# The first FFN half of a hybrid decoder step as seven block products in place of eight

## Chip, cores and metric

The kernel runs on one core of a Trainium2 chip. Its time is device microseconds of one execution; lower is better. TensorE has two clock levels, 1.2 and 2.4 GHz; the profile shows the granted one as a share of the higher.

## The reference

One inference step of a two-layer decoder trunk: 1024 prompt tokens and 64 new tokens (8 sequences of 8) go together through layer 0 (retention) and layer 1 (attention over a cache), each followed by a gated convolutional FFN. The change touches the first half of that FFN, the up-projection, here cut to what it computes:

```python
def conv_ffn(a, w_up, cw, cb, w_down, buf):      # a (B, L, 1024), w_up (1024, 5632)
    u = a @ w_up
    ext = jnp.concatenate([buf, u], axis=1)      # two earlier rows per sequence
    c = cb
    for i in range(3):
        c = c + cw[i] * ext[:, i:i + L]
    gate, val = c[..., :2816], c[..., 2816:]
    y = (jax.nn.gelu(gate, approximate=True) * val) @ w_down
    return y, ext[:, L:]
```

## The kernel before, in words

The program runs its stages one after another; each is a block in which every engine has its own instruction list and waits on semaphores. Per layer the FFN has three: `mix_out` (attention output product, norms, and the turned input of the FFN, left in SBUF), `ffn_up` (the stage of the change) and `ffn_down`.

All products are made in three passes to keep float32 accuracy: an operand x is split into a rounded high part and the rest, x = hi + lo (ScalarE copies hi, VectorE subtracts to get lo), and w x is taken as hi lo + hi hi + lo hi. So one product costs three matmuls per tile.

`ffn_up` has `KF` = 22 rounds per layer, one per block f of 128 hidden channels, in a loop of two rounds a pass. In round f, TensorE (line 1699) multiplies two weight blocks (gate x = 0, value x = 1), each 1024 x 128, with the 1088 token columns: 8 pieces k of the contraction, three passes, three column spans of 364, 364 and 360, that is 144 matmuls. ScalarE splits the weights of round f + 1 (line 1621) and VectorE their low parts (line 1653) while TensorE works. When a product is done, ScalarE copies it out of PSUM (lines 1634 and 1636) into `up` (prompt) and `us` (new tokens); VectorE applies the three taps (lines 1671 and 1675); ScalarE takes GELU (line 1639); VectorE multiplies gate and value (line 1680); ScalarE and VectorE split y (lines 1642, 1683 and 1685). GpSimd copies the convolution state in and out (lines 1727, 1732 and 1734) and issues the two stores of y (line 1738), from two buffers in turn. SyncE loads the 1 MB of weights of a round (line 1605). The first two loads were made during `mix_out`; `ffn_down` reads y back from memory, so it begins once the stores have landed.

The order of the work is written out by hand: each engine's list is in program order, and an instruction that waits holds up all behind it on its engine. SyncE's list is the queue of its DMAs.

Of the kernel before, what the change touches and what calls it, by code (L numbers as in the profile page):

```python
# [64 lines left out]
TILE_ORDER = (*range(PT - 1), PT, PT - 1)  # L65
PAGE = 128
# [82 lines left out]

class Program:  # L150
# [466 lines left out]
def mix_out(g, a, w_raw, loaded, w, w_next, cat, x, post_gain, pre_gain, h_out, tiles):  # L617
# [25 lines left out]
    a_hi, a_lo = a  # L643
# [17 lines left out]
    def columns_of(i, j):  # L661
        return slice(j * HK, j * HK + HK), slice(tiles[i] * P, tiles[i] * P + P)

    with nc.Block(no_gpsimd_drain=True) as block:
# [30 lines left out]
        def _(act):  # L695
# [59 lines left out]
        def _(dve):  # L755
# [72 lines left out]
        def _(pe):  # L828
# [737 lines left out]
def ffn_up(g, a, w_raw, w_up, w_next, taps, state_in, y_out, state_out):  # L1566


    nc = g.nc
# [4 lines left out]
    w_hi, w_lo = g.sb("w_hi", [P, U, 2, KD * P], F32R), g.sb("w_lo", [P, U, 2, KD * P], F32R)  # L1574
# [3 lines left out]
    y = g.sb("y", [P, TOK])  # L1578
    y_parts = [g.sb("y_hi", [P, U, ROWS], F32R), g.sb("y_lo", [P, U, SEQ], F32R)]
# [15 lines left out]
    with nc.Block(no_gpsimd_drain=True) as block:
        @block.sync
        def _(sp):
# [3 lines left out]

            def body(i):
# [3 lines left out]
            with sp.Fori(1, steps) as i:  # L1606
                body(i)
            sp.wait_ge(lo_done, 2 * KF)
            for s, part in enumerate(w_next):
                sp.dma_start(down_weights(w_raw)[:, s], part).then_inc(next_in, 16)  # L1610
            sp.wait_ge(next_in, 16 * len(w_next))

        @block.scalar
        def _(act):
            act.wait_ge(zeroed, 1)

            def split(f, i, u):
                need(act, w_in[u], 16 * i)
                need(act, u_in, 2 * (f - U) + 2)
                for x in range(2):  # L1620
                    nc.scalar.activation(w_hi[:, u, x], raw[:, u, x], ACT.Copy).then_inc(hi_done, 1)

            def body(i):
                for u in range(U):
                    f = i * U + u
                    if not last_of(f, KF):
                        split(f + 1, i + u, 1 - u)
                    for x in range(2):
                        act.wait_ge(u_in, 2 * f + x + 1)
                        need(act, tap2, 4 * (f - 1) + 2 * x + 2)  # L1630
                        need(act, state_kept, 4 * (f - 1) + 2 * x + 2)
                        for j, (c0, cn) in enumerate(SPANS):
                            cn = min(cn, SEQ - c0)
                            nc.scalar.activation(up[:, x, CW - 1 + c0:CW - 1 + c0 + cn],  # L1634
                                                 g.ps[:, 3 * x + j, 0:cn], ACT.Copy).then_inc(u_copied, 1)
                        nc.scalar.activation(us[:, x, :, CW - 1:], g.ps[:, 3 * x + 2, cn:cn + NS].rearrange(  # L1636
                            "p (b t) -> p b t", b=DB), ACT.Copy).then_inc(u_copied, 1)
                    act.wait_ge(tap2, 4 * f + 2)
                    nc.scalar.activation(cp[:, 0], cp[:, 0], ACT.Gelu_apprx_tanh).then_inc(gelu_done, 1)
                    act.wait_ge(y_done, f + 1)  # L1640
                    need(act, y_stored[u], 32 * i)
                    nc.scalar.activation(y_parts[0][:, u, 0:TOK], y[:], ACT.Copy).then_inc(y_hi_done, 1)
            split(0, 0, 0)
            repeat_ahead(act, steps, body)

        @block.vector
        def _(dve):
            nc.vector.memset(up[:, :, 0:CW - 1], 0.0).then_inc(zeroed, 1)

            def split(f, u):  # L1650
                for x in range(2):
                    dve.wait_ge(hi_done, 2 * f + x + 1)
                    nc.vector.tensor_tensor(w_lo[:, u, x], raw[:, u, x], w_hi[:, u, x].bitcast(F32),  # L1653
                                            ALU.subtract).then_inc(lo_done, 1)

            def body(i):
                for u in range(U):
                    f = i * U + u
                    if not last_of(f, KF):
                        split(f + 1, 1 - u)  # L1660
                    for x in range(2):
                        ch = f + x * KF
                        tap = lambda j: tp[:, bass.ds(ch, 1), j]
                        dve.wait_ge(u_copied, 8 * f + 4 * x + 4)
                        dve.wait_ge(state_set, 2 * f + x + 1)
                        if x == 0:
                            need(dve, y_done, f)
                        parts = ((cp[:, x, 0:SEQ], lambda j: up[:, x, j:j + SEQ]),
                                 (sample(cp[:, x]), lambda j: us[:, x, :, j:j + DS]))
                        for out, src in parts:  # L1670
                            nc.vector.tensor_scalar(out, src(0), tap(0), tap(3), ALU.mult, ALU.add).then_inc(tap0, 1)  # L1671
# [1654 lines left out]
```

## Time and profile before

| | us |
|---|---|
| Median of 3 runs | 3387.91 (3386.83 to 3392.64) |
| The profiled execution | 3400.93 |
| its span, first to last instruction | 3399.2 |
| TensorE busy in it | 3095.7 (91%) |
| VectorE busy | 1324.8 (39%) |
| ScalarE busy | 998.7 (29%) |
| GpSimd busy | 334.1 (10%) |

The span is shown whole; the stage of the change is two stretches of it, from about 623 to 1172 us and from about 2566 to 3117 us. PE is TensorE's matmuls, PEld its weight loads, DVE VectorE, ACT ScalarE, POOL GpSimd, SP SyncE. A share of busy time is a mean over stages that are bound by different things.

### The profile page before, as it was taken

What the parts mean: (1) busy time and instruction counts of PE and PEld (TensorE: products, weight loads), DVE (VectorE), ACT (ScalarE), POOL (GpSimd) and SP (SyncE); (2) the same over time, 40 slices, a digit from 0 to 9 for tenths busy, and PEclk for the clock granted to TensorE, in tenths of its full rate; (3) what the DMA queues carried; (4) which work ended last, traced back from release to release, by engine and by line L of the source; (5) the groups of instructions that cost most, each with busy time, mean ns of one, the idle gap of its engine ahead of it and who ended that gap; (6) DMA issues with size and microseconds to landing.
All of it is one profiled execution on the core that took longest, in us unless ns stands there. A gap on an engine that the chain in (4) does not pass through costs nothing. (4 is left out here: it accounts for less than half of the span.)

```text
span 3399.2 us, 51900 instructions
## 1 busy us (share of the span) xinstructions
PE 3095.7 (91%) x19321; PEld 2572.3 (76%) x19321; DVE 1324.8 (39%) x2531; ACT 998.7 (29%) x2155; POOL 334.1 (10%) x719
## 2 busy tenths in 40 slices
PE   6998879899999799979888998997698999996998
PEld 5886667899999778868783444443488999996887
DVE  3202654455555402230323444443244554554022
ACT  4312443322222212131223444442333222222020
POOL 0110220011111100001000111112101111111000
PEclk9998769999999899989999999998899999998999
DMA  5214443222322457731229999899732222325575
GB/s 201 95 76 130 136 171 112 106 97 82 102 76 89 139 230 283 268 147 73 89 62 357 327 362 331 321 357 341 267 141 82 90 93 85 102 64 188 214 277 197
DMA packets 205944, 591.33 MB, mean 174 GB/s; under 512 B 40753, under 2 KB 71858, under 8 KB 188610
## 3 DMA queue, kind: packets, MB, share of 16 engines
q1 hardware_dynamic: 169194, 483.99, 39.0%
q0 software_dynamic: 28576, 80.51, 7.6%
q10 hardware_dynamic: 7992, 24.41, 1.8%
q8 instruction: 112, 1.84, 0.2%
q14 instruction: 70, 0.57, 0.0%
HBM read 482.11 MB, written 106.71 MB: 173 GB/s over the span
## 5 line engine op out<-in xcount | busy, mean ns | idle before, releaser
L1699 PE MATMUL ps<-a_lo,ffn_up_w_hi 128*128 128x364 f32 (+1 forms) x2112 | 467.8, 330 | 8.5 <-DVE ffn_up_w_lo L1653 8.5
L1699 PE MATMUL ps<-a_hi,ffn_up_w_lo 128*128 128x364 f32 (+1 forms) x2112 | 467.0, 330 | 0.0
L1699 PE MATMUL ps<-a_hi,ffn_up_w_hi 128*128 128x364 f32 (+1 forms) x2112 | 467.0, 330 | 0.0
L1699 PEld LDWEIGHTS ps<-a_lo,ffn_up_w_hi 128*128 128x128 f32 x2112 | 367.9, 189 | 9.3 <-DVE ffn_up_w_lo L1653 9.3
L1699 PEld LDWEIGHTS ps<-a_hi,ffn_up_w_hi 128*128 128x128 f32 x2112 | 367.6, 188 | 0.0
L1699 PEld LDWEIGHTS ps<-a_hi,ffn_up_w_lo 128*128 128x128 f32 x2112 | 367.5, 188 | 0.0
L1977 PE MATMUL ps<-ffn_down_w_hi,ffn_down_y_lo 128*128 128x512 f32 x704 | 279.1, 397 | 54.6 <-DMA ffn_down_y_lo<-y_lo 51.1
L1978 PE MATMUL ps<-ffn_down_w_hi,ffn_down_y_hi 128*128 128x512 f32 x792 | 311.6, 393 | 0.0
L1979 PE MATMUL ps<-ffn_down_w_lo,ffn_down_y_hi 128*128 128x512 f32 x792 | 311.3, 393 | 0.0
L1634 ACT ACTIVATE ffn_up_up<-ps 128x364 f32<-128x364 f32 (+1 forms) x264 | 101.2, 457 | 589.3 <-PE ps L1699 589.3
L1671 DVE TENSOR_SCALAR ffn_up_cp<-ffn_up_up,ffn_up_tp 128x1024 f32<-128x1024 f32 x88 | 71.5, 813 | 466.0 <-ACT ffn_up_us L1636 466.0
L576 PE MATMUL ps<-project_w_lo,a_hi 128*128 128x512 f32 x608 | 238.6, 392 | 0.0
L574 PE MATMUL ps<-project_w_hi,a_lo 128*128 128x512 f32 x544 | 215.7, 397 | 21.5 <-DVE project_w_lo L529 19.3
L1675 DVE SCALAR_TENSOR_TENSOR ffn_up_cp<-ffn_up_up,ffn_up_tp,ffn_up_cp 128x1024 f32<-128x1024 f32 x176 | 225.7, 1282 | 0.0
L575 PE MATMUL ps<-project_w_hi,a_hi 128*128 128x512 f32 x544 | 214.0, 393 | 0.0
L1977 PEld LDWEIGHTS ps<-ffn_down_w_hi,ffn_down_y_lo 128*128 128x128 f32 x704 | 134.2, 191 | 87.9 <-DMA ffn_down_y_lo<-y_lo 54.4
L1979 PEld LDWEIGHTS ps<-ffn_down_w_lo,ffn_down_y_hi 128*128 128x128 f32 x792 | 150.8, 190 | 32.1
L1978 PEld LDWEIGHTS ps<-ffn_down_w_hi,ffn_down_y_hi 128*128 128x128 f32 x792 | 150.8, 190 | 30.8
L574 PEld LDWEIGHTS ps<-project_w_hi,a_lo 128*128 128x128 f32 x544 | 103.7, 191 | 43.0 <-DVE project_w_lo L529 19.3
L576 PEld LDWEIGHTS ps<-project_w_lo,a_hi 128*128 128x128 f32 x608 | 115.5, 190 | 24.3
L2911 ACT ACTIVATE attend_b_p<-ps,attend_b_neg_max 128x256 f32<-128x256 f32 (+7 forms) x130 | 87.0, 670 | 151.2 <-DVE attend_b_neg_max L3002 117.6
L2801 PE MATMUL ps<-attend_b_kr,attend_b_qc 128*32 128x512 f32 x1024 | 129.2, 626 | 0.0
(341 smaller groups left out, 4562.5 us busy)
## 6 DMA issues: line engine op xcount, KB each, us to landing
attend_b_kr<-in_cache_kt SPq DMA_DIRECT2D x256, 384.0 KB, 5.6
attend_b_vr<-in_cache_v SPq DMA_DIRECT2D x256, 384.0 KB, 6.2
w_raw<-in_w_up SPq DMA_DIRECT2D x44, 1024.0 KB, 7.3
ffn_down_y_hi<-y_hi SPq DMA_DIRECT2D x30, 1408.0 KB, 6.2
ffn_down_y_lo<-y_lo SPq DMA_DIRECT2D x30, 1408.0 KB, 10.2
y_hi<-ffn_up_y_hi POOLq DMA_DIRECT2D x44, 576.0 KB, 4.3
y_lo<-ffn_up_y_lo POOLq DMA_DIRECT2D x44, 512.0 KB, 7.8
w_raw<-in_w_down SPq DMA_DIRECT2D x44, 512.0 KB, 6.1
```

The lines of the kernel that those rows point to most:

```text
L574: nc.tensor.matmul(o, al, w_hi[:, k], start=(k == 0), stop=False)
L575: nc.tensor.matmul(o, ah, w_hi[:, k], start=False, stop=False)
L576: last = nc.tensor.matmul(o, ah, w_lo[:, k], start=False, stop=(k == KD - 1))
L1634: nc.scalar.activation(up[:, x, CW - 1 + c0:CW - 1 + c0 + cn], g.ps[:, 3 * x + j, 0:cn], ACT.Copy).then_inc(u_copied, 1)
L1671: nc.vector.tensor_scalar(out, src(0), tap(0), tap(3), ALU.mult, ALU.add).then_inc(tap0, 1)
L1675: nc.vector.scalar_tensor_tensor(out=out, in0=src(j), scalar=tap(j), in1=out, op0=ALU.mult, op1=ALU.add).then_inc(done, 1)
L1699: last = nc.tensor.matmul(g.ps[:, 3 * x + j, 0:cn], w, m[:, k, c0:c0 + cn], start=(k == 0 and n == 0), stop=(k == KD - 1 and n == 2))
L1977: nc.tensor.matmul(o, yl, w_hi[:, k], start=(k == 0), stop=False)
L1978: nc.tensor.matmul(o, yh, w_hi[:, k], start=(t == PT and k == 0), stop=False)
L1979: last = nc.tensor.matmul(o, yh, w_lo[:, k], start=False, stop=(k == KF - 1))
L2801: last = nc.tensor.matmul(g.ps[rows_of(q), bank, :], qc[:, b, i], kr[:, slot * GP:slot * GP + GP, c], start=False, stop=(i >= G))
L2911: nc.scalar.activation(p[:, s, 0:w], scores_of(s)[:, 0:w], ACT.Exp, bias=neg_max[:, s:s + 1], accum_out=sums[:, n % 2, s:s + 1]).then_inc( ...
```

## The change

The 1024 x 256 weights of a round (gate and value columns, two halves of the contraction) and the 1024 x 1088 tokens (two halves of the contraction, two halves of the tokens) are taken as 2 x 2 blocks: A11, A12 (gate), A21, A22 (value) and B11 to B22, 544 columns each. The Strassen form (Winograd's) makes seven products of blocks and of sums of blocks: P1 = A11 B11, P2 = A12 B21, P3 = S4 B22, P4 = A22 T4, P5 = S1 T1, P6 = S2 T2, P7 = S3 T3, with S1 = A21 + A22, S2 = S1 - A11, S3 = A11 - A21, S4 = A12 - S2; T1 to T4 are such sums of the B blocks. Then c11 = P1 + P2, u2 = P1 + P6, u3 = u2 + P7, u4 = u2 + P5, c12 = u4 + P3, c21 = u3 + P4 (T4 carries the sign), c22 = u3 + P5. Each product is again split high and low.

- `mix_out` leaves B11, B21, B22 split and B11, B12 whole, in block order, in place of `a_hi` and `a_lo`.
- At the start of each layer's stage VectorE and GpSimd make T1 to T4 (2176 elements a row each), and both engines split them.
- In each round GpSimd makes S1 to S4 of the next round and u2, u3, u4; VectorE makes seven low parts, the four joins c11, c12, c21, c22 (PSUM plus SBUF, straight into `up` and `us`), the later two taps, the product and y's low part; ScalarE makes seven high parts, copies P1, P5, P6 and P7 out of PSUM, and takes the first tap.
- A round's taps, product and y run in the following round (e = f - 1 below).
- SyncE issues the stores of y, from one buffer in place of two; the load of f + 3 stands before the store of f.

The core of the diff, without most waits and guards:

```diff
+            def hi_n(i):
...
+                    for h in halves(i):
+                        src = turned_half(i, h, j)
+                        if j == 0:
+                            kept = (raw_1, raw_2)[h][:]
+                            last = nc.scalar.activation(columns_of(i, h, kept), src, ACT.Copy)
+                        if (h, j) in block_of:
+                            last = nc.scalar.activation(columns_of(i, h, b_hi[:, block_of[h, j]]), src, ACT.Copy)
...
 def ffn_up(g, a, w_raw, w_up, w_next, taps, state_in, y_out, state_out):
...
         @block.sync
...
+            def free(f):
+                for w in (A11, A12, A22, S4):
+                    sp.wait_ge(w_lo_done[w], f + 1)
+            def load(f, u):
+                free(f - U)
+                sp.dma_start(raw[:, u], at(w_up, f)).then_inc(w_in[u], 16)
+            def store(f):
+                for dst, part, done in zip(y_out, (y_hi, y_lo), (y_new_done, y_lo_done)):
+                    sp.wait_ge(done, f + 1)
...
             def body(i):
                 for u in range(U):
-                    need(sp, lo_done, 2 * (i * U + u - U + 1))
-                    sp.dma_start(raw[:, u], at(w_up, i * U + u)).then_inc(w_in[u], 16)
+                    load(i * U + u + 3, 1 - u)
+                    store(i * U + u)
...
         @block.scalar
...
+            def window(w, u):
+                f, e, v = w, w - 1, 1 - u
...
+                    first_tap(e, 1)
+                    first_tap(e, 0)
...
+                    copy(kept[:], both(P1)).then_inc(kept_1, 1)
+                    hi(S3, f, u)
+                    hi(A11, f + 1, v)
+                    hi(A22, f, u)
+                    hi(S4, f, u)
...
+                    nc.scalar.activation(cp[:, 0], cp[:, 0], ACT.Gelu_apprx_tanh).then_inc(gelu_done, 1)
...
+                    copy(u2[:], both(P6)).then_inc(kept_6, 1)
+                    hi(A12, f + 1, v)
...
+                    need(act, y_stored, 32 * e)
+                    copy(y_hi[:, 0:TOK], cp[:, 0]).then_inc(y_hi_done, 1)
...
+                    copy(u4[:], both(P5)).then_inc(kept_5, 1)
...
+                    copy(kept[:], both(P7)).then_inc(kept_7, 1)
+                    hi(S2, f + 1, v)
+                    hi(S1, f + 1, v)
...
         @block.vector
...
+            def lo(w, f, u):
...
+                if w in (S1, S2):
+                    dve.wait_ge(summed[S4], f + 1)
+                V.tensor_tensor(w_lo[:, w], whole(u, w), f32(w_hi[:, w]), ALU.subtract).then_inc(w_lo_done[w], 1)
...
+            def turns():
+                t1, t2, t3, t4 = T_sum
+                V.tensor_tensor(t1, t3, t4, ALU.subtract).then_inc(t_made[0], 1)
+                lo(A11, 0, 0)
+                lo(A12, 0, 0)
+                dve.wait_ge(b22_whole, 1)
...
+                V.tensor_tensor(t3, t2, t3, ALU.subtract).then_inc(t_made[2], 1)
...
+                V.tensor_tensor(t2, t2, t1, ALU.subtract).then_inc(t_made[1], 1)
+                lo(S2, 0, 0)
...
+                dve.wait_ge(b21_whole, 1)
+                V.tensor_tensor(t4, t4, t2, ALU.subtract).then_inc(t_made[3], 1)
...
+                for x in (1, 0, 2, 3):
+                    t_split(x)
...
+            def join(name, f, x, other, row, half):
...
+                V.tensor_tensor(up_half(row, half), prompt(acc[x]), prompt(other), ALU.add)
+                V.tensor_tensor(us_half(row, half), new(acc[x]), new(other), ALU.add).then_inc(c_done[name], 1)
...
+            def window(w, u):
...
+                    join("12", e, P3, u4, 0, 1)
+                    later_taps(e, 1)
+                    lo(S1, f, u)
+                    later_taps(e, 0)
+                    join("11", f, P2, kept, 0, 0)
+                    lo(S3, f, u)
+                    lo(A11, f + 1, v)
...
+                    V.tensor_tensor(cp[:, 0], cp[:, 0], cp[:, 1], ALU.mult).then_inc(y_done, 1)
+                    lo(A22, f, u)
+                    lo(S4, f, u)
+                    low_y(e)
+                    lo(A12, f + 1, v)
+                    join("22", f, P5, kept, 1, 1)
+                    join("21", f, P4, kept, 1, 0)
+                    lo(S2, f + 1, v)
...
         @block.tensor
...
+            def product(x, f, *free):
+                w = weight[x]
+                pe.wait_ge(w_lo_done[w], f + 1)
...
+                for k in range(KH):
...
+                    for n, (s, m) in enumerate(((wh, m_lo), (wh, m_hi), (wl, m_hi))):
+                        for j in range(2):
...
+            def window(f, u):
...
+                product(P1, f, (kept_7, f))
+                product(P2, f, (c_done["21"], f))
+                product(P6, f, (c_done["12"], f))
+                product(P5, f, (c_done["22"], f), (kept_5, f))
+                product(P7, f, (kept_1, f + 1))
+                product(P4, f, (c_done["11"], f + 1))
+                product(P3, f, (kept_6, f + 1))
...
         @block.gpsimd
...
+            def put(f, x):
...
+                need(pool, tap2[x], f)
...
+            def window(w, u):
...
+                    keep(e, 1)
+                    keep(e, 0)
...
+                    for x in (1, 0):
+                        put(f, x)
+                    join(u2_done, f, u2, kept, kept_6, kept_1)
+                    join(u4_done, f, u4, u2, kept_5, u2_done)
+                    sums(f + 1, v, (S1, S2))
+                    join(u3_done, f, kept, u2, kept_7, u2_done)
+                    sums(f + 1, v, (S3, S4))
...
+            G.tensor_tensor(t2, f32(b_hi[:, 2]), f32(b_lo[:, 2]), ALU.add).then_inc(b22_whole, 1)
+            sums(0, 0, (S1, S2, S3, S4))
+            pool.wait_ge(t_made[0], 1)
+            G.tensor_tensor(t4, f32(b_hi[:, 1]), f32(b_lo[:, 1]), ALU.add).then_inc(b21_whole, 1)
...
-                    for dst, part in zip(y_out, y_parts):
-                        pool.dma_start(at(dst.rearrange("t p k c -> k p t c"), f), part[:, u].bitcast(F32).rearrange(
```

## Rows read from the trace of the kernel before

**Rows 1.** Windows view. Columns: stretch, its length, busy PE, PEld, DVE, ACT, POOL, clock, DMA, GB/s

```profile
800.00:900.00 100.00, 100.00 (x602) 100.00 (x601) 53.30 (x73) 27.99 (x50) 12.75 (x32) 1.00 0.27 87
...
2700.00:2800.00 100.00, 100.00 (x602) 100.00 (x601) 54.04 (x71) 28.31 (x52) 14.88 (x36) 1.00 0.28 88
```

**Rows 2.** The page's groups by line, ScalarE's copies out of PSUM

```profile
L1634 ACT ACTIVATE ffn_up_up<-ps 128x364 f32<-128x364 f32 (+1 forms) x264 | 101.2, 457 | 589.3 <-PE ps L1699 589.3
```

**Rows 3.** Timeline of TensorE in the stage. Columns: start, length, engine, line

```profile
804.34 0.66 PE L1699 MATMUL ps<-a_hi,ffn_up_w_hi 128*128 128x364 f32 x3
804.84 0.66 PE L1699 MATMUL ps<-a_hi,ffn_up_w_lo 128*128 128x364 f32 x3
```

**Rows 4.** Timeline of TensorE in another stage, 320 and 384 columns

```profile
1655.24 0.31 PE L2133 MATMUL ps<-a_lo,queries_w_hi 128*128 128x320 f32 x1
...
1655.68 0.31 PE L2133 MATMUL ps<-a_lo,queries_w_hi 128*128 128x320 f32 x1
...
1660.11 0.33 PE L2133 MATMUL ps<-a_lo,queries_w_hi 128*128 128x384 f32 x1
...
1660.63 0.33 PE L2133 MATMUL ps<-a_lo,queries_w_hi 128*128 128x384 f32 x1
```

**Rows 5.** VectorE: timelines in the stage and the next one, then groups by line

```profile
809.45 1.29 DVE L1675 SCALAR_TENSOR_TENSOR ffn_up_cp<-ffn_up_up,ffn_up_tp,ffn_up_cp 128x1024 f32<-128x1024 f32 x1
810.65 0.28 DVE L1675 SCALAR_TENSOR_TENSOR ffn_up_cp<-ffn_up_us,ffn_up_tp,ffn_up_cp 128x64 f32<-128x64 f32 x1
810.88 1.28 DVE L1675 SCALAR_TENSOR_TENSOR ffn_up_cp<-ffn_up_up,ffn_up_tp,ffn_up_cp 128x1024 f32<-128x1024 f32 x1
...
623.83 4.63 DVE L1653 TENSOR_TENSOR ffn_up_w_lo<-w_raw,ffn_up_w_hi 128x1024 fp32r<-128x1024 f32 x4 [1.12 <-ACT ffn_up_w_hi L1621]
...
1173.26 1.90 DVE L1913 TENSOR_TENSOR ffn_down_w_lo<-w_raw,ffn_down_w_hi 128x512 fp32r<-128x512 f32 x3 [0.70 <-ACT ffn_down_w_hi L1844]
...
L1680 DVE TENSOR_TENSOR ffn_up_y<-ffn_up_cp 128x1088 f32<-128x1088 f32 x44 | 56.9, 1293 | 4.0
...
L808 DVE TENSOR_TENSOR a_lo<-ps,a_hi 128x512 fp32r<-128x512 f32 x36 | 23.3, 681 | 4.3 <-ACT a_hi L734 4.3
```

**Rows 6.** ScalarE, groups by line in the stage

```profile
L1621 ACT ACTIVATE ffn_up_w_hi<-w_raw 128x1024 fp32r<-128x1024 f32 x88 | 87.4, 1043 | 2.5 <-DVE ffn_up_up L1648 2.5
...
L1639 ACT ACTIVATE ffn_up_cp<-ffn_up_cp 128x1088 f32<-128x1088 f32 x44 | 50.0, 1136 | 0.0
L1642 ACT ACTIVATE ffn_up_y_hi<-ffn_up_y 128x1088 fp32r<-128x1088 f32 x44 | 49.0, 1114 | 200.6 <-DVE ffn_up_y L1680 200.6
```

**Rows 7.** GpSimd, two memsets elsewhere, then its small copy (min, median, max)

```profile
L2641 POOL MEMSET attend_b_qc<- 128x2048 f32 x1 | 1.8, 1805 | 111.2 <-POOLq L2057 111.2
...
L2644 POOL MEMSET attend_b_qm<- 128x512 f32 x1 | 0.5, 526 | 0.0
...
L1727 POOL COPY ffn_up_us<-ffn_up_s_in x88: 201/210/1202, 626.0 to 3087.2; 128x16 f32 x80, 128x16 f32<-128x16 f32 x8
```

**Rows 8.** Timeline of VectorE and GpSimd at the stage's start

```profile
626.11 1.22 DVE L1653 TENSOR_TENSOR ffn_up_w_lo<-w_raw,ffn_up_w_hi 128x1024 fp32r<-128x1024 f32 x1
626.19 1.20 POOL L1727 COPY ffn_up_us<-ffn_up_s_in 128x16 f32<-128x16 f32 x1
```

**Rows 9.** Timelines at the ends of layer 0's stage

```profile
622.58 0.33 SPq L1598 DMA_DIRECT2D ffn_up_tp<-in_taps  x1
...
1154.34 0.66 PE L1699 MATMUL ps<-a_hi,ffn_up_w_lo 128*128 128x364 f32 x3
...
1164.74 0.99 POOL L1738 DMA_DIRECT2D y_hi<-ffn_up_y_hi  x1 [7.41 <-DVE ffn_up_y_lo L1685]
...
1172.42 0.33 SPq L1820 DMA_DIRECT2D ffn_down_y_hi<-y_hi  x1
```

**Rows 10.** DMA issues by line: KB each, median us to landing

```profile
w_raw<-in_w_up SPq DMA_DIRECT2D x44, 1024.0 KB, 7.3
...
y_lo<-ffn_up_y_lo POOLq DMA_DIRECT2D x44, 512.0 KB, 7.8
```

More of the change, by code:

```diff
@@ L147, in bc, with sbuf_twice @@
     return a.broadcast_to(shape)
+def sbuf_twice(nc, mem, name, shape):
+    with nc.sbuf_tensor(f"{name}_whole", shape, F32) as whole:
+        pass
+    return mem.enter_context(nc.sbuf_tensor(name, shape, F32R)), whole
 class Program:
@@ new lines, in ffn_up, with weights, whole, there @@
+    sample = lambda x: x[:, SEQ:TOK].rearrange("p (b t) -> p b t", b=DB)
+    def weights(u, w):
+        x, kh = {A11: (0, 0), A12: (0, 1), A22: (1, 1), S4: (1, 0)}[w]
+        return raw[:, u, x, kh * KH * P:(kh + 1) * KH * P]
+    def whole(u, w):
+        return w_sum[:, w] if w in (S1, S2, S3) else weights(u, w)
+    def there(f):
+        return not isinstance(f, int) or 0 <= f < KF
+    def windows(eng, body):
+        body(0, 0)
+        body(1, 1)
+        with eng.Fori(1, steps - 1) as i:
+            for u in range(U):
+                body(i * U + u, u)
+        for w in range(KF - 2, KF + 1):
+            body(w, w % U)
@@ L1643, in _, with hi @@
-            split(0, 0, 0)
-            repeat_ahead(act, steps, body)
+            copy = lambda out, x: nc.scalar.activation(out, x, ACT.Copy)
+            def hi(w, f, u):
+                if not there(f):
+                    return
+                if w in summed:
+                    act.wait_ge(summed[w], f + 1)
+                else:
+                    need(act, w_in[u], 16 * (f // U) if isinstance(f, int) else 8 * (f - u))
+                need(act, p_done[product_of[w]], f)
+                copy(w_hi[:, w], whole(u, w)).then_inc(w_hi_done[w], 1)
@@ new lines, in t_split, with first_tap @@
+            def t_split(x):
+                act.wait_ge(t_made[x], 1)
+                copy(T_hi[x], T_sum[x]).then_inc(t_hi_done[x], 1)
+            def first_tap(f, x):
+                for h in ("11", "12") if x == 0 else ("21", "22"):
+                    act.wait_ge(c_done[h], f + 1)
+                act.wait_ge(state_set[x], f + 1)
+                need(act, y_lo_done if x == 0 else y_done, f)
+                for out, src in parts(x):
+                    last = nc.scalar.activation(out, src(0), ACT.Identity, scale=tap(f, x, 0), bias=tap(f, x, 3))
+                last.then_inc(tap0[x], 1)
@@ L1646, in _ @@
+            act.wait_ge(zeroed, 1)
+            hi(A11, 0, 0)
+            hi(A12, 0, 0)
+            hi(S2, 0, 0)
+            hi(S1, 0, 0)
+            for x in (1, 0, 2, 3):
+                t_split(x)
+            windows(act, window)
         @block.vector
         def _(dve):
[L1648 to L1654, printed above, removed]
@@ L1688, in _ @@
             dve.wait_ge(zeroed, 1)
             dve.wait_ge(tables_in, 32)
[L1690 removed]
+            turns()
+            windows(dve, window)
         @block.tensor
         def _(pe):
[L1694 to L1701 removed]
@@ new lines, in join @@
+            def join(name, f, out, other, *ready):
+                for sem in ready:
+                    pool.wait_ge(sem, f + 1)
+                G.tensor_tensor(out[:], out[:], other[:], ALU.add).then_inc(name, 1)
+            def window(w, u):
+                f, e, v = w, w - 1, 1 - u
+                if there(e):
+                    keep(e, 1)
+                    keep(e, 0)
+                if there(f):
+                    for x in (1, 0):
[5 more added lines that the diff above has]
+                    sums(f + 1, v, (S3, S4))
@@ L1743, in _ @@
             state_stored.wait_all(pool, 16)
-            for u in range(U):
-                y_stored[u].wait_all(pool, 32 * steps)
     g.close()
```

317 lines of the change are left out of this document (198 added, 119 removed).

## The prediction

> **What bounds the kernel now.** I read the stretches of the windows view first, because the change touches one stage that runs once per layer. The reader is to see that in 100 us of that stage, in either layer, TensorE is busy for all 100 us at full granted clock with 602 matmuls, VectorE for 53 to 54, ScalarE for 28, GpSimd for 13 to 15 [rows 1]. Then the groups by line: ScalarE's copies out of PSUM sat idle for 589.3 us until TensorE was done [rows 2]. So the stage is bound by TensorE. It has 22 rounds per layer (one per hidden block f) of 144 matmuls; at 100/602 us each a round lasts 23.9 us. The timeline agrees: three matmuls of 364, 364 and 360 columns every 0.50 us [rows 3]. Layer 0's stage runs from 622.58 to the end of its last matmul at 1154.34 + 0.66 = 1155.0, that is 532.4 us, and after another 17.4 us of tail the next stage starts at 1172.42 [rows 9]. I take layer 1 as the same.
>
> **TensorE after the change.** Seven products of half size, each 4 x 3 x 2 matmuls of 272 columns: 168 per round. That width is not in the trace. At 320 columns the spacing is (1655.68 - 1655.24)/3 = 0.1467 us, at 384 it is (1660.63 - 1660.11)/3 = 0.1733 us, so 0.00042 us per column [rows 4]; 272 columns give 0.1267 us and a round 21.3 us. Below: columns alone, 272 x 0.00042 = 0.113 us (19.0 us a round). Above: the 320-column spacing itself (24.6 us). I take 21.3, since the line through two measured widths is close by. If TensorE stayed the bound, 44 rounds would give back 44 x 2.6 = 115 us.
>
> **VectorE and ScalarE.** VectorE's instructions are priced by their spacing in a full queue [rows 5]. Four 1024-element subtractions take 4.63 us in all and one alone 1.22, so 1.14 each; three of 512 take 1.90, with 0.69 for the last, so 0.61. A convolution tap (1024 + 64 elements) takes 810.88 - 809.45 = 1.43. The gate product is 1.29 - 0.08 = 1.21. A join, PSUM plus SBUF, 512 + 64 elements, is 0.68 - 0.08 + 0.21 = 0.81 (0.08 is 1.22 less 1.14, 0.21 is 1.43 less 1.22). A round now has seven low parts (4.27), four taps (5.72), four joins (3.24), the product (1.21) and y's low part (1.14 + 0.21): 15.8 us, under 21.3. Two taps moved to ScalarE; its round is seven 512-copies at about half of 1.04, four PSUM copies of 544 at about as much, two taps at 1.2, GELU and y's high part at 1.14 and 1.11 [rows 6]: some 10.5 us, hidden.
>
> **GpSimd, the unknown.** It loses its two store issues, about 1 us each [rows 9], and gets seven two-input sums: four of 512 elements, three of 544. No such instruction is in the trace. A memset has one stream and costs (1.805 - 0.525)/1536 = 0.00083 us per element and 0.10 fixed [rows 7]. One pass is the lower end (0.53 and 0.55; sum S = 3.75 us a round); a sum has three streams, and three passes one after another are the upper end (1.38 and 1.46; S = 9.9). I take two and a half, between streams that overlap in part and streams that don't, 1.17 and 1.23: S = 4 x 1.17 + 3 x 1.23 = 8.4. By itself that too fits under 21.3.
>
> But the two engines do not run freely beside each other. A GpSimd copy of 16 elements normally takes 0.21 us, but the one that began at 626.19, just behind a VectorE subtraction with both inputs in SBUF (626.11 to 627.33), took 1.20 us and ended with it [rows 7, 8]. I take it that the hold goes both ways. The Trainium skill says just that on its page "SBUF — State Buffer", section "Who interferes with whom": a VectorE instruction with two SBUF inputs and a GpSimd instruction that reads SBUF exclude each other for the whole instruction, whichever begins first. The trace agrees for VectorE first; no run here shows the other order.
>
> So I walk one round along VectorE's queue. GpSimd's first instruction there, the state copy, waits for both taps of the round before, and its sums queue behind it. Until then VectorE does one join, two taps, a low part and two taps: 0.81 + 2.86 + 0.61 + 2.86 = 7.14 us. From there GpSimd has its seven sums, and VectorE five low parts, the product and y's low part, 3.05 + 1.21 + 1.35 = 5.61, all with two SBUF inputs, so they add up: 5.61 + 8.37 + 0.4 for the small copies. The other three joins read PSUM and lie beside the sums. VectorE's last instruction, the low part of S2 of the next round, waits for GpSimd's last sum, and the next join is queued behind it: 0.61. Six hand-overs between instructions that wait for each other, put at 0.1 us (the copy of rows 8 ended 0.06 us after its hold): 0.6. Round = 14.36 + S = 22.7 us: the VectorE and GpSimd pair, not TensorE, is late. With one or two passes it is 18.1 or 21.2, so TensorE's 21.3 rules; with three it is 24.3.
>
> By the page "GPSIMD Engine Reference" of the Trainium skill, section "3.1 Elementwise", a GpSimd tensor_tensor of 2048 elements takes 4497 ns; estimated from that page in proportion, S would be 8.1, the round 22.4 and the time below about 3363 us.
>
> **Once per layer.** Before TensorE's fourth product can start, four operand sums and four splits of 2176 elements must be through VectorE (8 x 2.42, the 1024-row scaled), with four low parts (2.4), and two such sums and four weight sums through GpSimd (2 x 4.63 + 4.7 at two and a half passes). Held against each other: 21.8 + 14.0 + 0.4 to start = 36.2 us, then four products of 3.04: round one ends at 48.4 us. The tail: last join, ScalarE's tap, two taps, GELU, product, high and low part, 0.81 + 1.25 + 2.86 + 1.14 + 1.29 + 1.11 + 1.45 and six hand-overs = 10.5, then SyncE's store, 0.4 + about 7.8 to land [rows 10] = 18.7 against 17.4; between -2 and +1.3, I take +1. The attention output stage only gets a few more ScalarE copies in mid-stage, under matmuls: 0.
>
> **Queues.** SyncE issues load(f+3) before store(f), and each load also waits behind the store before it. Load(f+1) goes out when the low part of S4(f-1) is done, two thirds through that round, and lands 7.3 us later [rows 10], about as the next round begins; ScalarE first needs it some 4 us in. Cost 0; without that cover, at most 7.3 us less what is left of the round. The old y buffers were two deep, the new ones one: ScalarE waits for the store of the round before, which has half a round to land.
>
> **Sum.** A layer: 48.4 + 21 x 22.73 = 525.7 against 532.4, +1 for the tail: -5.7 us. Two layers: -11.4, so 3389.5 in place of 3400.93 of the profiled execution; that one lies 0.38% over the median of the runs, so 3376 beside 3387.91. This is close to the edge: at a round of 23.0 us (S = 8.64, 0.04 us more per sum) nothing is left.
>
> **Rivals.** (A) TensorE stays the bound. That needs GpSimd sums of two passes or less, or a hold that does not stop VectorE. With two passes round one is 2 x 3.73 + 4 x 0.95 = 11.3, with 21.8, 0.4 and 12.2: 45.7; a layer 45.7 + 21 x 21.3 = 493.0, two layers -77, 3311 at the median's level. Without any hold, the chain through t4 (13.9 us of GpSimd, then 5 x 2.42 + 0.61) ends round one at 38.8, and it is 3298. For it: neither engine alone needs 16 us. Against it: rows 8. (B) Slower: the sums take longer than 1.23 us on the mean, so the round passes 23.0 us and TensorE waits in every round for the low parts of S1 and S3. At three passes: round one 51.0, 21 x 24.26, two layers +58, 3446. For it: the sum has no slack, and every wait that I left out adds. Against it: the memset streams at one element per 0.83 ns, so three bare passes leave no overlap at all. (C) The narrower matmul costs as much as 320 columns: round 24.6, that is 48.4 + 21 x 24.6, two layers +66, 3453. Against it: the spacing follows the columns exactly between 320 and 384.
>
> **Chances.** The forecast 0.35 (its own range 3350 to 3392), A 0.26, B 0.34, C 0.05. A measurement of this kernel can tell 0.2% (6.8 us) from no change. Faster: 0.26 from A and 0.27 of the forecast, 0.53. Within: 0.07 of the forecast and 0.04 of B's lower end, 0.11. Slower: 0.36. The range runs from A with no hold, 3300, to three passes, 3446; beyond it lie C and what of B adds more waits.
>
> **What would show it.** In the windows view of the changed kernel, TensorE at full busy time in rounds of 21.3 us would be A; gaps ahead of the fifth and fourth products, behind VectorE's low parts of S3 and S1, the forecast or B, by a round of 22.7 or over 23. The hold shows as 512-element low parts well over 0.69 us and GpSimd sums of uneven length. The GpSimd group means decide S. Layer 0's fourth product should start about 36 us after the stage. The prediction is wrong if VectorE's instructions keep their durations beside the sums.

## The result and the profile after

The changed kernel takes 3432.74 us (median of 4 runs, 3429.49 to 3436.02) against 3387.37 for the kernel before (4 runs, 3386.61 to 3392.64): ratio 1.0124, 95% interval 1.0105 to 1.0142. It is slower by 45 us; I had forecast 3376, 12 us faster. Its profiled execution took 3436.02 us.

The stage is measured here from its first DMA to the next stage's first load of y, both in SyncE's timeline (the stores of y are on L1715, the next stage's weights on L1728):

```profile
622.24 0.33 SPq L1700 DMA_DIRECT2D ffn_up_tp<-in_taps  x1
...
1157.04 1.78 SPq L1728 DMA_DIRECT2D w_raw<-in_w_down  x4
1158.87 0.58 SPq L1715 DMA_DIRECT2D y_hi<-ffn_up_y_hi  x1
1159.49 2.10 SPq L1715 DMA_DIRECT2D y_lo<-ffn_up_y_lo  x1
...
1192.07 0.35 SPq L2065 DMA_DIRECT2D ffn_down_y_hi<-y_hi  x1
```

That is 569.8 us for layer 0 against 549.8 before [rows 9], and 570.0 against 550.8 for layer 1 (2581.89 to 3151.90; before 2566.04 to 3116.86). So the two stages are 39 us longer in the two profiled executions, which lie 35 us apart (3436.02 and 3400.93): the loss is in the stage. The windows view of the changed kernel, same columns as [rows 1]:

```profile
800.00:900.00 100.00, 92.90 (x713) 89.78 (x712) 77.17 (x110) 46.85 (x71) 53.13 (x54) 1.00 0.31 87
2700.00:2800.00 100.00, 93.42 (x718) 90.43 (x717) 76.07 (x114) 47.66 (x72) 54.51 (x58) 1.00 0.32 92
```

TensorE is no longer full: some 716 matmuls in 100 us make a round of 168 about 23.5 us long. TensorE takes the products in the order P1, P2, P6, P5, P7, P4, P3, so the fourth product of a round is P5 (the expectations also call it the fifth, by its name). Its timeline shows, in layer 0: the wait ahead of P5 in round one; P7 of rounds one and two; in a middle round the waits ahead of P7 (behind the low part of S3) and P4 (behind that of A22); P7 of the next round; and the end:

```profile
658.42 0.82 PE L1911 MATMUL ps<-ffn_up_t_lo,ffn_up_w_hi 128*128 128x272 f32 x2 [3.20 <-DVE ffn_up_w_lo L1817]
...
662.92 0.41 PE L1911 MATMUL ps<-b_raw,ffn_up_w_hi 128*128 128x272 f32 x2
...
683.97 0.41 PE L1911 MATMUL ps<-b_raw,ffn_up_w_hi 128*128 128x272 f32 x2
...
822.97 0.52 PE L1911 MATMUL ps<-b_raw,ffn_up_w_hi 128*128 128x272 f32 x2 [1.33 <-DVE ffn_up_w_lo L1817]
...
826.54 0.52 PE L1911 MATMUL ps<-b_raw,ffn_up_w_hi 128*128 128x272 f32 x2 [0.29 <-DVE ffn_up_w_lo L1817]
...
846.76 0.52 PE L1911 MATMUL ps<-b_raw,ffn_up_w_hi 128*128 128x272 f32 x2 [1.46 <-DVE ffn_up_w_lo L1817]
...
1162.32 0.41 PE L1911 MATMUL ps<-b_hi,ffn_up_w_lo 128*128 128x272 f32 x2
```

From P7 to P7 the first two rounds take 21.05 us each, without a wait; the next one takes 23.2, and from then on they take 23.5 to 23.8 (here 846.76 - 822.97 = 23.79).

Layer 0 beside the prediction. Round two's first product begins at 671.95, the last matmul ends at 1162.73.

| part of the stage | predicted | measured | difference |
|---|---|---|---|
| fourth product starts after | 36.2 | 36.2 | 0 |
| round one ends after | 48.4 | 49.7 | +1.3 |
| 21 rounds | 477.3 (22.73 each) | 490.8 (mean 23.37) | +13.5 |
| tail, last matmul to next stage | 18.4 | 29.3 | +10.9 |
| sum | 544.1 | 569.8 | +25.7 |

**A round.** GpSimd's seven sums of one round, and VectorE's instructions beside them:

```profile
823.06 1.67 POOL L1965 TENSOR_TENSOR ffn_up_u<-ffn_up_u,ffn_up_kept 128x544 f32<-128x544 f32 x1 [1.36 <-ACT ffn_up_u L1736]
827.70 2.03 POOL L1965 TENSOR_TENSOR ffn_up_u<-ffn_up_u 128x544 f32<-128x544 f32 x1 [2.96 <-ACT ffn_up_u L1736]
829.69 1.73 POOL L1946 TENSOR_TENSOR ffn_up_w_lo_whole<-w_raw 128x512 f32<-128x512 f32 x1
831.50 1.28 POOL L1946 TENSOR_TENSOR ffn_up_w_lo_whole<-ffn_up_w_lo_whole,w_raw 128x512 f32<-128x512 f32 x1
832.74 1.36 POOL L1965 TENSOR_TENSOR ffn_up_kept<-ffn_up_kept,ffn_up_u 128x544 f32<-128x544 f32 x1
834.06 1.30 POOL L1946 TENSOR_TENSOR ffn_up_w_lo_whole<-w_raw 128x512 f32<-128x512 f32 x1
835.44 1.29 POOL L1946 TENSOR_TENSOR w_raw<-w_raw,ffn_up_w_lo_whole 128x512 f32<-128x512 f32 x1
```
```profile
823.43 2.45 DVE L1880 TENSOR_TENSOR ffn_up_cp<-ffn_up_cp 128x1088 f32<-128x1088 f32 x1
...
827.28 1.22 DVE L1860 TENSOR_TENSOR ffn_up_y_lo<-ffn_up_cp,ffn_up_y_hi 128x1024 fp32r<-128x1024 f32 x1
828.42 1.86 DVE L1817 TENSOR_TENSOR ffn_up_w_lo<-w_raw,ffn_up_w_hi 128x512 fp32r<-128x512 f32 x1
834.13 0.69 DVE L1845 TENSOR_TENSOR ffn_up_up<-ps,ffn_up_kept 128x512 f32<-128x512 f32 x1 [3.85 <-POOL ffn_up_kept L1965]
```

The hold is there in both directions. GpSimd first: the gate product, 1.29 us before [rows 5], began at 823.43 under the u2 join (823.06 to 824.73) and took 2.45. VectorE first: the u4 join began at 827.70 under y's low part, which ran to 828.50, and took 2.03, of which 1.23 lie behind that end. (That is the order that no run showed when I cited the Trainium skill, "SBUF — State Buffer", section "Who interferes with whom"; the trace agrees.) A sum that nothing disturbs takes 1.28 to 1.30 us at 512 elements and 1.36 at 544: S = 4 x 1.29 + 3 x 1.36 = 9.2 us, or 8.9 by the spacing in the queue (1.24 and 1.32). I had taken 8.4.

**The tail.** TensorE waits for the next stage's y, once for 20.7 us before and for 33.1 now (view of its waits in 1140:1200, in total, times, longest; first of the kernel before):

```profile
PE ps L1977 <- DMA ffn_down_y_lo<-y_lo: 24.3, 2, 20.7
```
```profile
PE ps L2222 <- DMA ffn_down_y_lo<-y_lo: 33.1, 1, 33.1
```

The cause is to be seen in SyncE's rows above and ScalarE's here:

```profile
1168.30 1.11 ACT L1736 ACTIVATE ffn_up_y_hi<-ffn_up_cp 128x1088 fp32r<-128x1088 f32 x1 [14.85 <-DMA y_lo<-ffn_up_y_lo]
1169.32 0.61 ACT L1736 ACTIVATE ffn_up_u<-ps 128x544 f32<-128x544 f32 x1
```

VectorE has y of block KF-3 ready at 1135.6 (its low part runs from 1134.42 for 1.22 us), but SyncE stands at the wait for the last weights until 1157.04, issues four loads of the next stage's weights, and only then the store. It lands at 1168.3; ScalarE, whose single y buffer it frees, has the copy of P5 queued behind, and with it the last round's joins.

### The profile page after: what moved, and what is told of

Its sections match the earlier page's. It is cut to its first block and busy times, and to the rows that moved or that the text cites. A ratio compares the mean times of both kernels' runs of the same rounds, so it can differ in the third digit from the quotient of the medians.

```text
span 3434.4 us, 56030 instructions
## 1 busy us (share of the span) xinstructions
PE 3005.1 (87%) x20377; PEld 2458.4 (72%) x20377; DVE 1609.8 (47%) x2937; ACT 1222.4 (36%) x2397; POOL 783.8 (23%) x943
## 5 line engine op out<-in xcount | busy, mean ns | idle before, releaser
L1911 PE MATMUL ps<-ffn_up_t_hi,ffn_up_w_lo 128*128 128x272 f32 x1408 | 293.9, 291 | 0.0
L1911 PE MATMUL ps<-ffn_up_t_hi,ffn_up_w_hi 128*128 128x272 f32 x1408 | 293.6, 290 | 0.0
L1911 PE MATMUL ps<-b_lo,ffn_up_w_hi 128*128 128x272 f32 x1056 | 223.2, 293 | 21.1 <-DVE ffn_up_w_lo L1817 21.1
L1852 DVE SCALAR_TENSOR_TENSOR ffn_up_cp<-ffn_up_up,ffn_up_tp,ffn_up_cp 128x1024 f32<-128x1024 f32 x176 | 225.3, 1280 | 14.7 <-DVE ffn_up_cp L1852 12.3
L1911 PEld LDWEIGHTS ps<-ffn_up_t_hi,ffn_up_w_hi 128*128 128x128 f32 x1408 | 224.6, 191 | 0.0
L1911 PEld LDWEIGHTS ps<-ffn_up_t_hi,ffn_up_w_lo 128*128 128x128 f32 x1408 | 222.9, 191 | 0.0
L1911 PE MATMUL ps<-b_hi,ffn_up_w_lo 128*128 128x272 f32 x1056 | 219.9, 290 | 0.0
L1911 PE MATMUL ps<-b_hi,ffn_up_w_hi 128*128 128x272 f32 x1056 | 219.3, 289 | 0.0
L1911 PE MATMUL ps<-b_raw,ffn_up_w_hi 128*128 128x272 f32 x704 | 153.7, 300 | 62.4 <-DVE ffn_up_w_lo L1817 62.4
L1911 PEld LDWEIGHTS ps<-b_lo,ffn_up_w_hi 128*128 128x128 f32 x1056 | 167.1, 190 | 26.2 <-DVE ffn_up_w_lo L1817 21.9
L1817 DVE TENSOR_TENSOR ffn_up_w_lo<-w_raw,ffn_up_w_hi 128x512 fp32r<-128x512 f32 x176 | 171.7, 997 | 0.0
## 6 DMA issues: line engine op xcount, KB each, us to landing
ffn_down_y_lo<-y_lo SPq DMA_DIRECT2D x30, 1408.0 KB, 10.3
```

The source lines that it names most:

```text
L1817: V.tensor_tensor(w_lo[:, w], whole(u, w), f32(w_hi[:, w]), ALU.subtract).then_inc(w_lo_done[w], 1)
L1852: last = V.scalar_tensor_tensor(out=out, in0=src(j), scalar=tap(f, x, j), in1=out, op0=ALU.mult, op1=ALU.add)
L1911: last = nc.tensor.matmul(acc[x][:, j, 0:TC], s, m[:, k, j * TC:j * TC + TC], start=(k == 0 and n == 0), stop=(k == KH - 1 and n == 2))
```

## Experiments

The runs of the kernel before that lay beside them scattered more than the first ones (3379 to 3401 us), so the ratio to them decides, and with it the stage's length in the trace. A round is taken from P7 to P7 in layer 0: the mean of the 21 rounds, then the level of the late ones (from the twelfth on, without the last three). For e9 it is taken from VectorE's gate product to the next; by that the kernel before has 24.0 too.

| run | median us | ratio, 95% interval | stage, layers 0 / 1 | round, mean / late |
|---|---|---|---|---|
| the change | 3432.7 | 1.0124 [1.0105, 1.0142] | 569.8 / 570.0 | 23.4 / 23.7 |
| e1_tail | 3401.9 | 1.0045 [1.0017, 1.0072] | 557.4 / 555.7 | 23.4 / 23.7 |
| e2_act_order | 3422.0 | 1.0098 [1.0077, 1.0119] | 566.0 / 564.4 | 23.2 / 23.5 |
| e3_vjoin | 3379.8 | 0.9970 [0.9952, 0.9989] | 545.5 / 545.6 | 22.4 / 22.6 |
| e4_start | 3422.1 | 1.0102 [1.0074, 1.0130] | 565.8 / 564.7 | 23.3 / 23.6 |
| e5_all_vector | 3327.2 | 0.9808 [0.9783, 0.9833] | 518.2 / 519.5 | 21.15 / 21.3 |
| e6_memset | 3317.3 | 0.9783 [0.9767, 0.9800] | 512.3 / 514.0 | 21.05 / 21.05 |
| e7_all | 3291.4 | 0.9704 [0.9686, 0.9722] | 500.2 / 500.3 | 21.15 / 21.3 |
| e8_half_joins | 3358.7 | 0.9920 [0.9889, 0.9950] | 534.0 / 532.5 | 21.7 / 21.9 |
| e9_before_sync | 3386.3 | 0.9984 [0.9964, 1.0003] | 547.4 / 547.1 | 24.0 / 24.0 |

**e1_tail: the last stores ahead of the last wait.**

```diff
             store(KF - 4)
+            store(KF - 3)
+            store(KF - 2)
             free(KF - 1)
...
-            for f in range(KF - 3, KF):
-                store(f)
+            store(KF - 1)
```

> The last part of the stage. In the changed kernel TensorE waits 33.1 us between layer 0's last block product and the next stage (20.7 before), where the prediction had one us more than before. Theory: it is SyncE's order. The store of block KF-3 is ready at 1135.6 us but stands behind the wait for the last weights (1157.0), and then goes out behind four loads; ScalarE's next copy of y waits for it until 1168.3, with the copies of the fifth and seventh product queued behind it. Here the stores of KF-3 and KF-2 go out ahead of that wait: TensorE's wait falls to about 22 us, 11 us less per layer, 3411 us (3406 to 3417); the rounds stay at 23.4 us. Rival: the tail is the bare chain from the last product to the landing of the last store: no change, 3430 to 3436.

In SyncE's timeline the store of KF-2 now goes out at 1151, ahead of the four loads, and that of KF-3 a round earlier:

```profile
614.61 0.33 SPq L1700 DMA_DIRECT2D ffn_up_tp<-in_taps  x1
...
1151.01 0.37 SPq L1715 DMA_DIRECT2D y_hi<-ffn_up_y_hi  x1
1153.33 0.37 SPq L1715 DMA_DIRECT2D y_lo<-ffn_up_y_lo  x1
1153.86 2.67 SPq L1730 DMA_DIRECT2D w_raw<-in_w_down  x4
...
1171.99 0.35 SPq L2066 DMA_DIRECT2D ffn_down_y_hi<-y_hi  x1
```

The stage is 12.4 and 14.3 us shorter, TensorE's wait 20.4 us, and the ratio fell by 0.8% (27 us) with the round unchanged. The theory holds, and its price was a little higher than I expected (3402 is 4 us under my range). From the last matmul to the next stage it is now 16.6 us (1155.44 to 1171.99).

**e9_before_sync: that part of the change alone, in the kernel before.** GpSimd's two store issues go, SyncE gets load f+3, store f, and the same end as in the change.

```diff
                 for u in range(U):
...
+                    load(i * U + u + 3, 1 - u)
+                    store(i * U + u, u)
...
-                    for dst, part in zip(y_out, y_parts):
-                        pool.dma_start(at(dst.rearrange("t p k c -> k p t c"), f), part[:, u].bitcast(F32).rearrange(
```

> One part of the change alone: the kernel before, with its stores of y issued by SyncE in the changed kernel's order (load f+3, store f; the last three stores behind the next stage's weights). Theory (a store on SyncE costs nothing by itself; what cost 12 us per layer in the changed kernel was that the wait for its last weights came late and that y is one buffer deep): here the wait for the last weights ends a round earlier, at about 1119 us, and y is two deep, so no change, 3383 to 3395 us. Rival (SyncE's stores land late behind its loads wherever they stand): each layer's tail is longer by several us, 3400 us or more.

No change that can be told (0.9964 to 1.0003; in the trace the stages are 2.4 and 3.7 us shorter). Stores on SyncE cost nothing by themselves. This kernel differs from the change both in the end of its wait for the last weights (1115.58, where the change has 1157.04) and in the depth of y, so no run tells whether one of the two alone makes the same order cost 12 us a layer.

**e2_act_order: is the round a chain of hand-overs?** ScalarE's copy of P5 moves ahead of its copy of y.

```diff
...
+                    copy(u4[:], both(P5)).then_inc(kept_5, 1)
                 if there(e):
                     act.wait_ge(y_done, e + 1)
                     need(act, y_stored, 32 * e)
                     copy(y_hi[:, 0:TOK], cp[:, 0]).then_inc(y_hi_done, 1)
...
-                    copy(u4[:], both(P5)).then_inc(kept_5, 1)
```

> The round of 23.4 us. ScalarE's copy of the fifth product, for which GpSimd's u4 join waits, stands behind ScalarE's copy of y, which waits for VectorE's product; here it goes ahead of that copy. Theory (the prediction's: GpSimd sums and VectorE instructions with two SBUF inputs exclude each other, so that their times add up, 14.4 + S with S 9.2 us in place of 8.4): the order is no matter, rounds stay at 23.2 to 23.6 us, 3425 to 3440 us. Rival (a chain of hand-overs: product, y copy, u4 copy, then GpSimd's queue u4, S1, S2, u3, S3, S4): GpSimd's queue begins 3 to 4 us earlier, the round falls to 21.4 to 22.4 us, 3345 to 3390 us.

```profile
800.00:900.00 100.00, 92.37 (x723) 90.63 (x722) 94.16 (x115) 48.72 (x75) 57.97 (x57) 1.00 0.32 97
```

The round is 23.2 us on the mean and 23.5 late, 0.2 less than in the change. VectorE's idle time went: its busy share rose from 77 to 94, its low parts from `w_raw` took 1519 ns on the mean in place of 974 (700:1100), and the stage gained 4 to 6 us. So most of the waits had turned into holds. The hand-over chain is out as the cause, the sum of both engines' times stands. The time is 3 us under my lower bound, and by the ratios alone the gain on the change is not clear of noise.

**e8_half_joins: the slope on GpSimd's time.**

```diff
-                G.tensor_tensor(out[:], out[:], other[:], ALU.add).then_inc(name, 1)
+                G.tensor_tensor(out[:, 0], out[:, 0], other[:, 0], ALU.add).then_inc(name, 1)
```

> Leaves out half of the three joins u2, u3, u4 (272 of 544 columns) in the changed kernel, nothing else changed: the slope of the round on GpSimd's time. A half join should take some 0.72 us against 1.35, so S = 9.2 - 1.9 = 7.3 us. Theory (round = 14.4 + S down to TensorE's bound): 21.7 us, with TensorE's own small waits 21.5 to 22.0, 3365 us (3350 to 3385). Rival (the round is set by something other than the sums' length): 23.0 us or more, over 3415 us.

```profile
800.00:900.00 100.00, 97.09 (x767) 96.00 (x766) 75.94 (x117) 50.03 (x76) 50.53 (x59) 1.00 0.35 100
```

An undisturbed half join takes 0.77 us, so S = 4 x 1.29 + 3 x 0.77 = 7.5 and 14.36 + S = 21.8; the late rounds take 21.9. With the change's 14.36 + 9.2 = 23.6 against 23.7, the form of the prediction holds at two values of S.

**e3_vjoin: the joins where the products lie.** VectorE adds P6, P5, P7 straight out of PSUM; ScalarE's three copies and GpSimd's three joins go.

```diff
+            def u_join(f, out, x, other, done, *ready):
...
+                V.tensor_tensor(out[:], both(x), other[:], ALU.add).then_inc(done, 1)
...
+                    u_join(f, u2, P6, kept, u2_done)
...
+                    u_join(f, u4, P5, u2, u4_done, u2_done)
+                    u_join(f, kept, P7, u2, u3_done, u2_done, c_done["11"])
...
-                    join(u2_done, f, u2, kept, kept_6, kept_1)
-                    join(u4_done, f, u4, u2, kept_5, u2_done)
-                    join(u3_done, f, kept, u2, kept_7, u2_done)
```

> The three joins u2, u3, u4 by VectorE, which reads the products where they lie in PSUM; ScalarE's copies of the fifth, sixth and seventh product go, GpSimd keeps the four weight sums. Theory: S falls from 9.2 to 5.1 us and the waits of GpSimd on ScalarE's copies go; the exclusive time is 14.4 + 5.1 = 19.5 us, with three joins of some 0.75 us 21.7 at the most, so TensorE's 21.3 us is the bound or nearly: rounds 21.3 to 21.8, 3353 us (3340 to 3370). Rival 1: VectorE, with three more joins in its queue, is what the round waits for: 23 us or more, not under 3410 us. Rival 2: start and tail, not the rounds, hold the loss: the rounds shorten by under 0.5 us, 3410 to 3430.

Half right: faster than before, but the round is 22.4 us, not 21.3 to 21.8, VectorE is busy for 94% of it, and the time is 10 us over my range. Its rows, and the last two of the four sums that are left:

```profile
837.31 1.90 DVE L1877 TENSOR_TENSOR ffn_up_cp<-ffn_up_cp 128x1088 f32<-128x1088 f32 x1
839.13 3.46 DVE L1807 TENSOR_TENSOR ffn_up_w_lo<-w_raw,ffn_up_w_hi 128x512 fp32r<-128x512 f32 x2
842.51 1.30 DVE L1854 TENSOR_TENSOR ffn_up_y_hi<-ffn_up_cp,ffn_up_y_hi 128x64 fp32r<-128x64 f32 x1
```
```profile
840.31 1.73 POOL L1945 TENSOR_TENSOR ffn_up_w_lo_whole<-w_raw 128x512 f32<-128x512 f32 x1
842.12 1.62 POOL L1945 TENSOR_TENSOR w_raw<-w_raw,ffn_up_w_lo_whole 128x512 f32<-128x512 f32 x1
```

Two low parts take 3.46 us in place of 1.28 and a 64-element subtraction 1.30 in place of 0.23. I had let the joins lie beside the sums, but the sums met the low parts instead: with all of it in one queue, VectorE's 15.8 + 2.2 and the sums' 5.1 are 23.1 us, and the 21.7 was too low. e5 and e6 tell whether that is the hold or just a full queue.

**e5_all_vector: no sum on GpSimd.** On top of e3, the four weight sums go to VectorE.

```diff
+                    sums(f + 1, v, (S1, S2))
                     u_join(f, kept, P7, u2, u3_done, u2_done, c_done["11"])
+                    sums(f + 1, v, (S3, S4))
...
-                    G.tensor_tensor(out, m, n, op).then_inc(summed[x], 1)
+                    V.tensor_tensor(out, m, n, op).then_inc(summed[x], 1)
```

> The joins on VectorE from PSUM as in the run before with a round of 22.4 us, and now the four weight sums on VectorE too: GpSimd keeps its small copies alone. Theory (GpSimd's sums cost VectorE, whose queue was busy for 94.5% there, their own time, because either holds the other): the 5.1 us of GpSimd sums that VectorE waits out become 4 x 0.61 = 2.4 us of its own, VectorE's round 15.8 + 2.2 + 2.4 = 20.4 us and some waits, so TensorE's 21.3 rules: rounds 21.3 to 21.7, 3340 us (3325 to 3355). Rival (no hold, VectorE's queue by itself was full at 22.4 us): 2.4 us more in every round, 24 to 25 us, over 3440 us.

```profile
800.00:900.00 100.00, 100.00 (x801) 100.00 (x800) 93.56 (x156) 45.30 (x67) 7.24 (x28) 1.00 0.37 108
```

With more work of its own VectorE is no busier (93.6%), and TensorE is full in this stretch, as in the first eleven rounds: 21.05 us each. From then on a round takes 21.3 (P7 to P7 here 21.27):

```profile
947.87 0.52 PE L1930 MATMUL ps<-b_raw,ffn_up_w_hi 128*128 128x272 f32 x2
...
969.14 0.52 PE L1930 MATMUL ps<-b_raw,ffn_up_w_hi 128*128 128x272 f32 x2
```

VectorE repeats its gate product every 21.3 us from the first rounds on: its queue, with small waits of its own, is now the longer of the two by 0.25 us, and TensorE, late after round one, takes eleven rounds to catch up with it. Taking the sums over gained 1.6% on e3, so the rival is out.

**e6_memset: GpSimd busy without reading.** On top of e3, each weight sum is cut to two columns and a constant written over the rest.

```diff
-                    G.tensor_tensor(out, m, n, op).then_inc(summed[x], 1)
+                    G.tensor_tensor(out[:, 0:2], m[:, 0:2], n[:, 0:2], op)
+                    G.memset(out[:, 2:], 0.5).then_inc(summed[x], 1)
```

> Leaves out the four weight sums (all but two columns of each): in the kernel with the joins on VectorE, GpSimd writes a constant in their place, a 512-column memset that reads nothing. Theory (what costs VectorE time is GpSimd's reading beside an instruction with two SBUF inputs): low parts stay at 0.68 and the product at 1.3 us beside the memsets, the round falls from 22.4 to TensorE's 21.3 to 21.6 us, 3340 us (3330 to 3355). Rival 1 (VectorE's queue alone fills 22.4 us): no change, 3375 to 3385. Rival 2 (any GpSimd instruction holds): VectorE's instructions are still lengthened, by up to 0.5 us per memset, round 21.8 to 22.3.

VectorE's group of low parts from w_raw (mean ns behind the busy time), in 700:1100, first of e3, then of e6, and rows of GpSimd and VectorE in e6:

```profile
L1807 DVE TENSOR_TENSOR ffn_up_w_lo<-w_raw,ffn_up_w_hi 128x512 fp32r<-128x512 f32 x72 | 86.9, 1226 | 0.0
```
```profile
L1807 DVE TENSOR_TENSOR ffn_up_w_lo<-w_raw,ffn_up_w_hi 128x512 fp32r<-128x512 f32 x74 | 49.0, 683 | 0.0
```
```profile
823.04 0.52 POOL L1946 MEMSET ffn_up_w_lo_whole<- 128x510 f32 x1
...
845.12 0.88 POOL L1945 TENSOR_TENSOR ffn_up_w_lo_whole<-ffn_up_w_lo_whole,w_raw 128x2 f32<-128x2 f32 x1
```
```profile
822.37 1.28 DVE L1807 TENSOR_TENSOR ffn_up_w_lo<-w_raw,ffn_up_w_hi 128x512 fp32r<-128x512 f32 x2
...
844.73 1.22 DVE L1856 TENSOR_TENSOR ffn_up_y_lo<-ffn_up_cp,ffn_up_y_hi 128x1024 fp32r<-128x1024 f32 x1
```

1226 ns against 683: the extra was the hold, not the queue. TensorE is full in every round (21.05 us), and the time is 13 us under the range expected. The memset keeps its 0.52 us beside a low part, and the two low parts their 1.28 together; the two-column sum, which reads, is held to 0.88 us by y's low part.

**e4_start: the start alone, in the change.**

```diff
+                V.tensor_tensor(t2, f32(b_hi[:, 2]), f32(b_lo[:, 2]), ALU.add).then_inc(b22_whole, 1)
...
+            turns()
             dve.wait_ge(tables_in, 32)
-            turns()
...
-            G.tensor_tensor(t2, f32(b_hi[:, 2]), f32(b_lo[:, 2]), ALU.add).then_inc(b22_whole, 1)
```

The second rebuilt block moves in the same way.

> The start of the stage: the two blocks that GpSimd rebuilds from high and low part (4.77 and 6.99 us there) are rebuilt by VectorE, which no longer waits for the tables first. Theory (the two engines exclude each other, so what counts is the sum of both): 4.8 us of VectorE take the place of 9.5 us of GpSimd, the fourth product starts 31.5 us after the stage in place of 36.2, 4.7 us per layer, 3423 us (3419 to 3428). Rival (each engine by itself, VectorE's queue is the path): VectorE has 4.8 us more to do, the fourth product starts at 38 to 41 us, 3437 to 3443 us.

The fourth product starts 31.9 us after the stage (611.54 to 643.43), and the stage is 4.0 and 5.4 us shorter; the ratio is 0.2% lower, which is not clear of noise. The edit also takes away VectorE's wait for the tables (3.5 us in the change), but by each engine alone that would leave 36.2 - 3.5 + 4.8 = 37.5 us, so the rival is out all the same. Giving VectorE more work made the start shorter, as the sum of both engines' times asks.

**e7_all: all of it.** e5 with e1's order of stores, the rebuilt blocks on VectorE, and P5 ahead of P6 in round one (the block sums of the start are reordered to suit).

> Joins and weight sums on VectorE, SyncE's stores of KF-3 and KF-2 ahead of the wait for the last weights, and at the start the rebuilt blocks on VectorE with the fifth product ahead of the sixth in round one. Theory (rounds, start and tail add up): 3340 for the rounds, 27 us less as the order of stores alone gave, 10 us less at the start: 3303 us (3285 to 3320). Rival: what the tail and the start gave is in part the same time as the rounds' (a later TensorE hides them): 3320 to 3345.

```profile
618.07 0.33 SPq L1700 DMA_DIRECT2D ffn_up_tp<-in_taps  x1
...
1118.30 0.35 SPq L2067 DMA_DIRECT2D ffn_down_y_hi<-y_hi  x1
```

The stage is 500.2 us, 50 us a layer under the kernel before; the time 3291 us is 0.9686 to 0.9722 of it. The three parts add up nearly: 518.2 in e5, less 12.4 of e1 and 4.0 of e4, would be 501.8. Each by itself came out otherwise, though. Against e5 the start gave 7.7 us (P7 of round one begins 30.4 us after the stage in place of 38.1; P5 ahead of P6 is part of that) and the tail 10.3 (16.4 in place of 26.8).

## Why the prediction was wrong

- TensorE's round, 21.3 us, was right and a little high: 21.05 wherever nothing holds it up, as in every round of e6. A matmul of 272 columns takes 0.125 us there, where the line through 320 and 384 columns gave 0.127, so rival C is out.
- The mechanism of the round was right, rival A is out: both engines' times add up, and the form 14.36 + S gives 23.6 and 21.8 us where the late rounds took 23.7 and 21.9. That it fits so closely is in part luck. The join c11, which I had laid beside the sums, stands ahead of them while GpSimd is idle (821.53 to 822.32, 0.8 us), and GpSimd's small copies, 0.4 us in the form, lengthened nothing of VectorE's in that round. And TensorE waits behind S3 and A22, not behind S3 and S1 as I wrote.
- The size of S was wrong, and that is the first step that failed: "two and a half" passes, 1.17 and 1.23 us, measured 1.29 and 1.36. It moved the round from 22.7 to 23.4 on the mean, over the break-even of 23.0 that I had named; 13.5 us a layer. (The late rounds, 23.7, would have cost more; the two rounds at 21.05 ahead of them gave some back, a term that the sum did not have.) This is rival B's price, and by itself would have made the kernel some 16 us slower. The estimate in proportion from the Trainium skill, "GPSIMD Engine Reference", section "3.1 Elementwise" (S = 8.1), missed in the same way: its rate per element agrees with the trace's long sum, 4.77 us for 2176 elements, but a short sum costs more than in proportion.
- The start, 36.2 us, was right, but to the tenth by luck: with the measured sums its GpSimd part is 2 x 4.77 + 4 x 1.29 = 14.7 us, not 14.0. Round one then ended 1.3 us late because TensorE, after standing idle (11.0 us ahead of its third product, 3.2 ahead of its fourth), ran its pairs of matmuls every 0.45 us in place of 0.25 until 661.3. The granted clock was 0.57 in 658:662, mostly the lower of its two levels, and 1.00 in 662:672; I had no term for that.
- The tail is the second step that failed: "18.7 against 17.4", and under queues "Cost 0". I priced the last store alone and walked SyncE's queue only in mid-stage. At its end the order is wait, four loads, stores, and with the single y buffer that holds ScalarE: 10.9 us a layer, which e1 gives back in full: its tail of 16.6 us lies within the -2 to +1.3 around 17.4 that I had priced, so the chain was right and the queue was not. No rival had it.
- Together 25.7 us a layer, 51 of the 57 us between forecast and median. The rest is the step from the profiled execution to the median, 0.38% before and 0.1% here (10 us), less 4 us by which the profiled execution was shorter outside the stage; I have no cause for either.

## What to carry to other kernels

Where two engines hold each other, count their instructions as one queue: work moved off a busy engine can make it later, and here the kernel gained when VectorE took GpSimd's sums back, with the products read where they lie in PSUM. An estimate whose break-even lies 3% off in one price (S 8.64 against 8.37) needs the price of that very instruction, fixed part included. When a queue is walked, its last rounds are walked too: the last wait of a loop moves every store that stands behind it.

## What the runs showed of the hardware

Undisturbed, GpSimd's two-input sum takes 0.77 (e8), 1.29, 1.36 and 4.77 us at 272, 512, 544 and 2176 elements, close to 2.1 ns an element and 0.2 us fixed (an estimate from these four). Beside VectorE's instructions with two SBUF inputs it is held, even at two columns (0.20 to 0.88 us), and holds them, while a 510-column memset on GpSimd does neither. VectorE's joins, which take one input from PSUM, kept their 0.69 us beside the sums. A hold can be much longer than the instruction: it lengthened a 64-element subtraction from 0.23 to 1.30 us (e3), and at the start of the change a low part from 0.69 to 5.30 us, beside GpSimd's sum of 2176 elements. I had not expected that.
